# Moving every fourth squared activation of an MLP from GpSimd to VectorE

### What is the reference?

```python
def _layer(x, ...):
    hn = _rmsnorm(x, norm_mix)
    z = hn @ w_in
    ...
    hr, new_h = _rglru(xr_c, h_state, ...)
    y_rnn = hr * jax.nn.gelu(gate)
    ...
    mix = jnp.concatenate([_rmsnorm(y_rnn, out_norm_rnn), _rmsnorm(y_conv, out_norm_conv)], axis=-1)
    x = x + mix @ w_out
    hm = _rmsnorm(x, norm_mlp)
    x = x + jnp.square(jax.nn.relu(hm @ w_up)) @ w_down      # 1024 -> 4096 -> 1024
    return x, new_conv, new_h, new_dw
```

### What does the change do?

VectorE squares all 32 up tiles of a chunk at their places in its list, each from the PSUM tile and the relu buffer; GpSimd keeps only its DMA issues. The semaphore of GpSimd's squares is gone, and all who waited for it (the bank allocation, ScalarE's relu three tiles on, the first down tile) wait for VectorE's count instead. Nothing else in VectorE's list is moved.

```diff
-        g_h2 = sem("g_h2")
...
-        def nh2(F):
-            return F // 4 * 3 + min(F % 4 + 1, 3)
...
-                tiles += [(("up", F), (g_h2, F // 4 + 1) if f % 4 == 3 else (v_h2, nh2(F)))]
+                tiles += [(("up", F), (v_h2, F + 1))]
...
                         if m == 0 and k % 4 == 0:
                             F = 32 * c + k + 3
-                            e.wait_ge(v_h2, nh2(F))
-                            e.wait_ge(g_h2, F // 4 + 1)
+                            e.wait_ge(v_h2, F + 1)
...
                     if F >= 3:
-                        if (F - 3) % 4 != 3:
-                            e.wait_ge(v_h2, nh2(F - 3))
-                        else:
-                            e.wait_ge(g_h2, (F - 3) // 4 + 1)
+                        e.wait_ge(v_h2, F - 2)
...
                 for f in range(32):
                     F = 32 * c + f
-                    if f % 4 != 3:
-                        e.wait_ge(a_relu, F + 1)
-                        e.tensor_tensor(out=hT[:, f, :n], in0=bank_of("up", F)[:, :n], in1=t_relu[F % 3][:, :n], op=ALU.mult).then_inc(v_h2, 1)
+                    e.wait_ge(a_relu, F + 1)
+                    e.tensor_tensor(out=hT[:, f, :n], in0=bank_of("up", F)[:, :n], in1=t_relu[F % 3][:, :n], op=ALU.mult).then_inc(v_h2, 1)
...
-            for c in range(NM):
-                n = MCH[c][1]
-                more = c + 1 < NM
-                if c > 0:
-                    e.wait_ge(p_dn, 8 * c)
-                for f in range(3, 32, 4):
-                    F = 32 * c + f
-                    e.wait_ge(a_relu, F + 1)
-                    e.tensor_tensor(out=hT[:, f, :n], in0=t_relu[F % 3][:, :n], in1=t_relu[F % 3][:, :n], op=ALU.mult).then_inc(g_h2, 1)
```

### Where does the old version spend its time?

The page is one execution under the profiler, slowest core; times in us unless marked ns, Lnnn a source line. Parts: engine busy times, 40 slices in busy tenths (PEclk is TensorE's granted clock), DMA queues, the critical chain, the costliest instruction groups (busy, mean ns, idle before and its releaser), DMA issues.

```text
span 905.2 us, 13688 instructions; the slowest of 8 cores (894.8 to 905.2 us)
## 1 busy us (share of the span) xinstructions
PE 813.7 (90%) x4532; PEld 444.3 (49%) x4532; DVE 498.8 (55%) x812; ACT 430.5 (48%) x670; POOL 59.8 (7%) x67
## 2 busy tenths in 40 slices
PE   1872999899979788897999999999999999999994
PEld 0430455445544564454555555555555555555552
DVE  6488457578547656664228742388414973224223
ACT  2595445766666765653336532465214743043101
POOL 0000000000000000120001200011000120001000
PEclk9987899999999999999999999999999999999997
DMA  8998259989964969999556793559945589445243
GB/s 233 193 244 164 46 105 212 151 111 147 168 154 74 192 79 216 290 220 276 184 176 191 193 326 123 173 176 200 317 146 173 160 178 308 153 174 171 82 157 77
DMA packets 64418, 161.03 MB, mean 178 GB/s; under 512 B 15968, under 2 KB 49248, under 8 KB 52064
## 3 DMA queue, kind: packets, MB, share of 16 engines
q1 hardware_dynamic: 56688, 137.66, 52.9%
q0 software_dynamic: 7664, 22.51, 18.2%
HBM read 161.00 MB, written 34.25 MB: 216 GB/s over the span
## 4 chain that ended last, share of the span: by engine, by line
PE 70%; DMA 11%; DVE 7%; ACT 5%; issue 4%; SPq 2%; DVEq 0%; ACTq 0%
PE ps L656 24%; PE ps L639 19%; PE ps L415 10%; PE ps L537 5%; DMA wup_b<-r 3%; PE ps L393 2%; PE ps L433 2%; DMA r<-wup_b 2%; DMA xc<-gg_spill 2%; DMA r<-w_in_a 2%; PE ps L472 2%; DMA gg_spill<-r 1%; PE ps L452 1%; SPq L1613 1%; PE ps L482 1%
## 5 line engine op out<-in xcount | busy, mean ns | idle before, releaser
L639 PE MATMUL ps<-hn,r 128*128 128x428 bf16 (+1 forms) x1280 | 236.5, 345 | 4.3 <-ACT hn L874 2.9
L656 PE MATMUL ps<-r 128*128 128x428 bf16 (+1 forms) x1280 | 232.3, 341 | 0.3 <-DVE xall L1327 0.3
L639 PEld LDWEIGHTS ps<-hn,r 128*128 128x128 bf16 x1280 | 125.9, 99 | 110.8 <-issue 9.6
L656 PEld LDWEIGHTS ps<-r 128*128 128x128 bf16 x1280 | 124.1, 97 | 105.8 <-issue 0.7
L1038 ACT ACTIVATE r<-ps 128x428 f32<-128x428 f32 (+1 forms) x160 | 81.6, 521 | 108.9 <-PE ps L639 95.7
L1487 DVE TENSOR_TENSOR r<-ps,r 128x428 bf16<-128x428 f32 (+1 forms) x120 | 69.4, 593 | 68.9 <-ACT r L1038 68.8
L415 PE MATMUL ps<-hn,r 128*128 128x428 bf16 (+2 forms) x480 | 93.4, 349 | 1.5 <-DVE r L1225 1.3
L1585 POOL TENSOR_TENSOR r<-r 128x428 bf16<-128x428 f32 (+1 forms) x40 | 45.4, 1136 | 471.2 <-ACT r L1038 471.2
L415 PEld LDWEIGHTS ps<-hn,r 128*128 128x128 bf16 x480 | 47.7, 100 | 42.9 <-issue 5.8
L1335 DVE TENSOR_TENSOR ps<-ps,rsH 128x428 f32<-128x428 f32 (+1 forms) x24 | 14.6, 610 | 92.0 <-PE ps L656 92.0
L537 PE MATMUL ps<-r 128*128 128x428 bf16 (+1 forms) x320 | 58.2, 341 | 1.6 <-DVE r L1214 1.6
(11 more groups left out here) (139 smaller groups left out, 883.1 us busy)
## 6 DMA issues: line engine op xcount, KB each, us to landing
r<-wdn_b SPq DMA_DIRECT2D x40, 1024.0 KB, 6.0
r<-wup_b SPq DMA_DIRECT2D x36, 1024.0 KB, 6.6
xall<-xT SPq DMA_DIRECT2D x8, 1712.0 KB, 13.7
wdn_b<-w_dn POOLq DMA_DIRECT2D x8, 1024.0 KB, 16.5
r<-w_in_b SPq DMA_DIRECT2D x8, 768.0 KB, 12.9
yT<-xall SPq DMA_DIRECT2D x3, 1712.0 KB, 17.2
wup_b<-w_up POOLq DMA_DIRECT2D x4, 1024.0 KB, 10.2
r<-w_up POOLq DMA_DIRECT2D x4, 1024.0 KB, 18.9
```

The lines of the kernel that those rows point to most:

```text
L639: ins = e.matmul(b[:, :n], lhsT=wu[U % 4][:, k, mi * 128:(mi + 1) * 128], rhs=hn[:, k, :n], start=(k == 0), stop=(k == 7))
L656: ins = e.matmul(b[:, :n], lhsT=wd[(U + 2) % 3][:, k, :], rhs=hT[:, k, :n], start=(k == 0), stop=(k == 31))
```

### How long did it take before?

| what | value |
|---|---|
| time, median of 3 runs | 919.4 us (917.9 to 919.67) |
| profiled execution, its own time | 906.72 us |
| span of its slowest core (core 7) | 905.2 us |
| spans of all eight cores | 894.8 to 905.2 us |
| mean granted TensorE clock, per core | 0.965 to 0.972 of full speed |
| PE (TensorE matmul) busy | 813.7 us (90%) |
| DVE (VectorE) busy | 498.8 us (55%) |
| ACT (ScalarE) busy | 430.5 us (48%) |
| POOL (GpSimd) busy | 59.8 us (7%), of it 45.4 us in the squares |

### Faster or slower?

Run time went up by 1.2%.

The changed kernel takes 928.68 us in the median against 919.08 us for the kernel before beside it; the ratio is 1.0121, 95% interval 1.0071 to 1.0171, so it is about 11 us slower. Some executions of either kernel fall into a slower state, in which the cores of a die run at a lower clock; the medians are over all 22 runs, the ratio and its interval over the fast ones alone. The profiled execution took 919.58 us (906.72 before).

A forecast was written before the change was run, and what follows sets the result against it. From the first down stage TensorE was taken to set the MLP's pace; 6 us for chunk 0's wait, 2 for the clock and 4 for chunks 1 to 3 summed to 12 us more, giving 931 us, range 924 to 938.

The forecast's parts named there:

- chunk 0's wait: First down tile of chunk 0: TensorE waits for tile 31's square behind y_rnn; net about 6 us.
- the clock behind it: Chunk 0, after the long wait: TensorE's work runs at a lower clock, costing about 2 us.
- chunks 1 to 3: Down stages of chunks 1 to 3: 1 us of wait in chunk 1, the others alike or little worse; about 4 us.
- VectorE's added work costs nothing in the up stages: Up stages: 8 added squares of 0.593 us per chunk, 23.7 us in all, fit VectorE's idle time, costing TensorE nothing.
- TensorE's wait for the last square: Chunk 0's first down tile: TensorE stops after 28 of 32 matmuls and stands some 11.5 us for tile 31's square.
- two older waits of 2.95 and 2.50 us: Chunk 0: TensorE's existing waits there fall into the new wait of some 11.5 us, leaving net about 6 us.
- `y_rnn` would come later by one added square: Chunk 1: y_rnn, at 518.62 before, starts one added square later; tile 31 ready near 521.7, 1 us of wait.

### Why was the prediction right, and one term of it too large?

**The main cause.** The change puts the square of a chunk's last up tile behind `y_rnn`, a multiplication of the next chunk's recurrent branch, in VectorE's list. In chunk 0 that multiplication waits for a DMA; before the change GpSimd made the square on its own meanwhile. Now TensorE stops in the first down tile after 28 of 32 matmuls and waits 12.16 us on core 7 (7.78 to 12.16 us on the eight cores) for one square of 0.57 us. From the start of `y_rnn` to the first matmuls that need its result the eight cores take 12.16 us on average where they took 4.04: 8.1 us lost in chunk 0, whenever the load lands. With all squares left on VectorE and only `y_rnn` put behind the last of them, the kernel took 0.996 of the time before (0.9907 to 1.0013), where the change took 1.0121 (1.0071 to 1.0171). With only the last square of each chunk moved to VectorE it took 1.0142 (1.0075 to 1.021). The order of one instruction is the cost; the number of squares is not, within these intervals.

**The time.** 931 us were forecast; 919.08 us times 1.0121 is 930.2 us, and the median of the runs is 928.68 us. The forecast of 12 us more was 6 for chunk 0's wait, 2 for the clock behind it and 4 for chunks 1 to 3. The first two together fit (8 forecast, 8.1 measured on average over the cores); the third was twice too large, within a range of 924 to 938 us that was wide enough for it.

**That VectorE's added work costs nothing in the up stages** held, up to a small rest. VectorE got 22.2 us more to do (69.4 to 91.6 us in the squares; 23.7 had been forecast). With all squares on VectorE and `y_rnn` behind the last one TensorE was busy for all of 400 us in chunks 1 to 4 on core 7. In chunk 0's up stage, with the change, TensorE showed a new wait of 0.81 us for VectorE on that core, but from chunk 0's fifth up matmul to its first down matmul the stage grew only from 53.35 to 53.49 us.

**Chunk 0, the wait.** TensorE's wait for the last square was forecast at 11.5 us and measured 12.16 on core 7. That two older waits of 2.95 and 2.50 us would fall into it held too: both are gone, net 6.7 us where 6 were forecast. (On average over the cores it is 10.15 less 3.8, net 6.3 us.) This net has a plain reading. While the load is on its way TensorE has the end of down tile 0, the statistics and down tile 1 to do, 0.7 + 1.35 + 5.6 us; the kernel before did them in that time, the changed one does them behind it. On core 7 it starts again 2.58 us after `y_rnn` does, needs 9.61 us for that work at partly lower clock, and so reaches the matmuls that need `y_rnn`'s result after 12.19 us; the kernel before reached them after 4.03 us. With `y_rnn` put behind the last square TensorE still waited 8.30 us on core 7 for the load, but there these matmuls came 4.04 us after the start of `y_rnn`, as in the kernel before: the wait for the load was there all along, and what the change lost was the work that had filled it.

**Chunk 0, the clock.** 2 us were forecast from another core's row at the lower clock; on core 7 it is about 2.1 us, by the rows behind the wait. After the wait the granted clock was 0.73 over 6 us, where it had been 1.00 in the same place before, and 1.00 again from 426 us on. The Trainium skill, "Trainium Architecture — The Big Picture", section "What this means for kernel authors", says that TensorE runs at 1.2 or 2.4 GHz depending on recent activity; the trace agrees, with 8 matmuls that took 2.87 us behind the wait and 1.51 us in the kernel before.

**Chunks 1 to 3** is the term that was mis-sized: 4 us were forecast, as waits for the last square in each of these chunks, and 0.49 + 0.49 + 1.14 = 2.1 us measured on core 7. With `y_rnn` put behind the last square in chunk 0 alone the same three waits stood in the trace, and the ratio was 1.0024 (0.997 to 1.0078). The step that failed is that `y_rnn` would come later by one added square, 0.6 us. Against the start of the down stage it came at 3.06 us before (518.62 - 515.56) and at 3.15 us after (526.98 - 523.83) in chunk 1, only 0.1 us later, because another instruction ahead of it became shorter. VectorE's small copy of the scan's last column took 0.61 us there before and 0.17 us after: before, it stood still until GpSimd's square was done. The timeline of the kernel before, then that after, core 7 (L1585 is a square on GpSimd, L1204 and L1197 are the copy, L652 the down matmuls):

```profile
516.54 1.12 POOL L1585 TENSOR_TENSOR r<-r 128x428 bf16<-128x428 f32 x1 [4.69 <-ACT r L1038]
517.07 0.61 DVE L1204 COPY hcar<-ti 128x2 f32<-128x2 f32 x1
```
```profile
523.83 5.25 PE L652 MATMUL ps<-r 128*128 128x428 bf16 x28
...
525.85 0.17 DVE L1197 COPY hcar<-ti 128x2 f32<-128x2 f32 x1
```

GpSimd's square ends at 517.66 and the copy at 517.68. Taking GpSimd's work away gave back 0.44 us in this place, and this the forecast left out: tile 31's square came 0.49 us too late for TensorE in chunk 1, where 1 us was forecast.

**The sum on core 7.** From the fifth up matmul to the end the kernel took 10.4 us more. Of these 8.16 us lie between the start of `y_rnn` in chunk 0 and the matmuls that need its result, and 2.1 us in chunks 1 to 3. The load for `y_rnn` landed 0.71 us later after the fifth up matmul than in the trace before (67.98 against 67.27 us), and the stretch from the last matmul's start to the end of the span was 0.53 us shorter. Whether the change has a part in these last two is not shown: in the one trace of the kernel before, the load's landing already differs by 7 us from core to core (60.69 to 67.83).

### What carries over to other kernels?

Before work moves from one engine to another, read what it will stand behind in the new engine's list: here nearly all of the 40 squares fitted into idle time for nothing, and the one behind a wait for a DMA set most of the price. What the next stage needs first belongs ahead of any instruction that waits for a transfer, however short both are. And a wait that overlaps with other waits costs only what it keeps from being done meanwhile: subtract the waits that are swallowed, and add what the clock costs after a long rest. Where such a wait ends with a transfer that lands at another time on each core, count from the landing: the wait was 7.78 to 12.16 us long here, the loss behind the landing 8.1 us on average.

### What did the hardware show that had not been expected?

In the rows below GpSimd and VectorE shut each other out for whole instructions. They show two squares on GpSimd (L1585) in the kernel before, beside VectorE's long fp32 operations (L1139, L1164) and its own squares (L1487) on core 7:

```profile
504.47 1.93 DVE L1139 TENSOR_TENSOR mb<-ta 128x1712 f32<-128x1712 f32 x1
504.97 2.19 POOL L1585 TENSOR_TENSOR r<-r 128x428 bf16<-128x428 f32 x1 [4.89 <-ACT r L1038]
...
509.16 1.93 DVE L1164 SCALAR_TENSOR_TENSOR ti<-ti,mb 128x1712 f32<-128x1712 f32 x1
...
510.75 1.10 POOL L1585 TENSOR_TENSOR r<-r 128x428 bf16<-128x428 f32 x1 [3.60 <-ACT r L1038]
511.01 1.11 DVE L1487 TENSOR_TENSOR r<-ps,r 128x428 bf16<-128x428 f32 x2
```

Both GpSimd squares end 0.76 us after VectorE's operation does (507.16 - 506.40 and 511.85 - 511.09), whenever they began; undisturbed one takes 0.90 us. The last row's two squares, each with one operand in PSUM, ran beside GpSimd at their usual 0.55 us apiece. The Trainium skill, "SBUF — State Buffer", section "SBUF: two separate sides", names this an exclusive lock on a port pair that a VectorE operation with two SBUF inputs, or in a two-port mode, and a GpSimd operation hold for the whole instruction; the trace agrees, with VectorE's small copy that took 0.61 instead of 0.17 us behind a GpSimd square, and the GpSimd square that took 2.19 instead of 0.90 us behind a VectorE operation. In which mode the copy ran no row shows.
